# Hybrid two-layer decoder step: first norms wait for fewer loads; second-layer weights loaded in earlier stages

## The diff under test

The first stage: the norm of the sample rows waits for its gain row and goes ahead of the masking of `w_s`; three vector loads go to the sync engine's queue behind the projection weights. The softmax stage loads the second layer's convolution and gate weights. The attention stage loads its query, key and value weights into the memory of the prompt keys, once those are no longer read. The first norm of the second layer waits for its gain row alone.

```diff
@@ even_project, first block
-            loads = s2.sems("x vec ws pages")
+            loads = s2.sems("x g vec ws pages")
-            step = Chain(s2.sem("step"), "mask_ws turn_ws mixT square meansq rstd xn turn xT project gates "
+            step = Chain(s2.sem("step"), "square meansq rstd xn turn xT mask_ws turn_ws mixT project gates "
@@ sync
                     sp.dma_start(w[:, k, :], io["even_w_in"][k * P:(k + 1) * P, :]).then_inc(w_in[k], 16)
+                    sp.dma_start(b_sT[:], io["gmlp_b_s"].rearrange("g t -> t g")).then_inc(loads["vec"], 16)
+                    sp.dma_start(w00[:], io["gmlp_w_s"][:, 0, 0].partition_broadcast(NB)).then_inc(loads["vec"], 16)
+                    sp.dma_start(b0[:], io["gmlp_b_s"][:, 0].partition_broadcast(NB)).then_inc(loads["vec"], 16)
@@ scalar (the same three loads are taken out here)
-                act.dma_start(g_row[:], io["norm_g"][0, :].partition_broadcast(P)).then_inc(loads["vec"], 16)
+                act.dma_start(g_row[:], io["norm_g"][0, :].partition_broadcast(P)).then_inc(loads["g"], 16)
...
@@ vector
-                dve.wait_ge(loads["vec"], 7 * 16)
+                dve.wait_ge(loads["g"], 16)
                 step.wait(dve, "xn")
                 nc.vector.scalar_tensor_tensor(xs, xs, rstd[0:NB, :], g_row[0:NB, :], ALU.mult, ALU.mult).then_inc(step.sem, 1)
+                dve.wait_ge(loads["vec"], 6 * 16)
@@ decode_softmax, sync (ahead of the wait for the two stores)
+                small = keep["odd_small"]
+                sp.dma_start(keep["cb"][:], io["conv_b"].rearrange("(c p) -> p c", p=P)).then_inc(small, 16)
+                for j in range(4):
+                    sp.dma_start(keep["cw"][:, :, j], io["conv_w"][j, :].rearrange("(c p) -> p c", p=P)).then_inc(small, 16)
+                sp.dma_start(keep["w_gate"][:], io["odd_w_in"][:, 3 * CW:ODD_COLS].rearrange("(k p) c -> p k c", p=P)).then_inc(small, 16)
+                sp.dma_start(keep["b_if"][:, 0:CH], io["odd_b_i"].partition_broadcast(P)).then_inc(small, 16)
+                sp.dma_start(keep["b_if"][:, CH:2 * CH], io["odd_b_f"].partition_broadcast(P)).then_inc(small, 16)
@@ attend
-        KT = s.sb("KT", [P, HP, SEQ])
+        KT = keep["shared"][:].rearrange("p (h s) -> p h s", h=HP)
@@ sync, behind the last pages of cached values
+            sp.wait_ge(used, 2 * STEPS)
+            sp.wait_ge(maxed, STEPS)
+            for i, (n, landed) in enumerate((("w_q", keep["w_qk"]), ("w_k", keep["w_qk"]), ("w_v", keep["w_v"]))):
+                sp.dma_start(keep["shared"][:, 2 * D * i:2 * D * i + 2 * D].rearrange("p (h c e) -> p h c e", h=CH, c=2),
+                             io[n].rearrange("h (c p) e -> p h c e", p=P)).then_inc(landed, 16)
@@ mlstm (its own loads of wq, wk, wv, cb, cw, b_if and the gate columns are taken out)
+        wq, wk, wv = (keep["shared"][:, 2 * D * i:2 * D * i + 2 * D].rearrange("p (h c e) -> p h c e", h=CH, c=2) for i in range(3))
+        w_gate, cw, cb, b_if = (keep[n] for n in ("w_gate", "cw", "cb", "b_if"))
@@ gpsimd
-                pool.wait_ge(loads, 16 * 10)
-
+                wait_stage(pool, q["msq"], 0)
+                nc.gpsimd.tensor_tensor(rstd[:], msq[:], keep["minus_half"][:], ALU.pow).then_inc(q["rstd"], 1)
+                pool.wait_ge(loads, 16 * 2)
                 nc.gpsimd.tensor_tensor(ngh[:], ngh[:], keep["half"][:].to_broadcast([P, D]), ALU.mult).then_inc(const, 1)
...
-                norm(0)
@@ vector
-                dve.wait_ge(loads, 16 * 10)
-                dve.wait_ge(const, 10)
+                dve.wait_ge(g_in, 16)
...
                 mean_square(0)
                 normed(0)
+                dve.wait_ge(small_in, 16 * 8)
+                dve.wait_ge(const, 10)
@@ tensor, first tile (the sample rows' gates read w_gate too)
-                        pe.wait_ge(w_gate, 16)
+                        pe.wait_ge(small_in, 16 * 8)
-                        op = nc.tensor.matmul(B[2][:, 0:8], xT[:, k, :], w[:, k, GATES:GATES + 8], start=k == 0, stop=k == KC - 1)
+                        op = nc.tensor.matmul(B[2][:, 0:8], xT[:, k, :], w_gate[:, k, :], start=k == 0, stop=k == KC - 1)
```

More of the change, by code:

```diff
@@ L151, in _ @@
                     sp.dma_start(w[:, k, :], io["even_w_in"][k * P:(k + 1) * P, :]).then_inc(w_in[k], 16)
+                with nc.allow_non_contiguous_dma(reason="small vectors"):
+                    sp.dma_start(b_sT[:], io["gmlp_b_s"].rearrange("g t -> t g")).then_inc(loads["vec"], 16)
+                    sp.dma_start(w00[:], io["gmlp_w_s"][:, 0, 0].partition_broadcast(NB)).then_inc(loads["vec"], 16)
+                    sp.dma_start(b0[:], io["gmlp_b_s"][:, 0].partition_broadcast(NB)).then_inc(loads["vec"], 16)
                 sp.dma_start(pages[:], io["page_table"].rearrange("(o b) p -> o (b p)", o=1)).then_inc(loads["pages"], 16)
@@ L190, in _ @@
                                         fill=-NEG, base=0, pattern=[[1, P]], channel_multiplier=-1).then_inc(const, 1)
-                pool.wait_ge(loads["ws"], 16)
-                nc.gpsimd.affine_select(out=w_s_in[:], in_=w_s_in[:], compare_op=ALU.is_ge, fill=0.0, base=0,
-                                        pattern=[[0, BG], [-1, P]], channel_multiplier=1).then_inc(step.sem, 1)
                 step.wait(pool, "meansq")
@@ L197, in _ @@
                 nc.gpsimd.tensor_tensor(rstd[0:NB, :], msq[0:NB, :], keep["minus_half"][0:NB, :], ALU.pow).then_inc(step.sem, 1)
+                pool.wait_ge(loads["ws"], 16)
+                step.wait(pool, "mask_ws")
+                nc.gpsimd.affine_select(out=w_s_in[:], in_=w_s_in[:], compare_op=ALU.is_ge, fill=0.0, base=0,
+                                        pattern=[[0, BG], [-1, P]], channel_multiplier=1).then_inc(step.sem, 1)
                 step.wait(pool, "lnvar")
@@ L208, in _ @@
                 act.dma_start(b_f[:], io["even_b_f"].partition_broadcast(P)).then_inc(loads["vec"], 16)
[L209 to L212, removed]
+                act.wait_ge(loads["x"], 16)
+                nc.scalar.activation(xT[0][0:NB, :, :].rearrange("p a b -> p (a b)"), xs, ACT.Square, accum_out=ssq[0:NB, :]).then_inc(step.sem, 1)
+                step.wait(act, "xT")
+                nc.scalar.activation(xT[0][:, :, 0:NB], TR[0][:, 0:KC * NB].rearrange("p (k b) -> p k b", b=NB), ACT.Copy).then_inc(step.sem, 1)
                 step.wait(act, "mixT")
@@ L216, in _ @@
                 op.then_inc(step.sem, 1)
[L217 to L221, removed]
                 step.wait(act, "gates")
@@ L274, in _ @@
                 pe.wait_ge(const, 13)
+                step.wait(pe, "turn")
+                for k in range(KC):
+                    op = nc.tensor.transpose(TR[0][:, k * NB:(k + 1) * NB], xs[:, k * P:(k + 1) * P], keep["ident"][0:NB, 0:NB])
+                op.then_inc(step.sem, 1)
                 step.wait(pe, "turn_ws")
@@ L277, in _ @@
                     op = nc.tensor.transpose(TR[g // 4][:, (g % 4) * P:(g % 4 + 1) * P], w_s_in[:, g, :], keep["ident"][:])
[L278 to L281, removed]
                 op.then_inc(step.sem, 1)
@@ L1404, in mlstm @@
         s = Scope(nc, st, "ml")
[L1405 to L1410, removed]
+        w = s.sb("w", [P, KC, 3 * CW])
+        wq, wk, wv = (keep["shared"][:, 2 * D * i:2 * D * i + 2 * D].rearrange("p (h c e) -> p h c e", h=CH, c=2) for i in range(3))
+        vectors = keep["scores"][:].rearrange("p b h g -> p (b h g)")
+        g_row, ngh, skiph = (vectors[:, D * i:D * i + D] for i in range(3))
+        w_gate, cw, cb, b_if = (keep[n] for n in ("w_gate", "cw", "cb", "b_if"))
         bank_stack = st.enter_context(ExitStack())
@@ L1418, in mlstm @@
             s2 = Scope(nc, st2, "mp")
-            x = s2.sb("x", [P, D])
+            x = keep["shared"][:, 6 * D:7 * D]
             xT = s2.sb("xT", [P, KC, P])
@@ L1432, in mlstm @@
             smT = s2.sb("smT", [P, CH, P])
-            skx = s2.sb("skx", [P, D])
+            skx = vectors[:, 3 * D:4 * D]
             ssq, msq, rstd = (s2.sb(n, [P, 1]) for n in ("ssq", "msq", "rstd"))
@@ L1445, in mlstm @@
             loads, const = s2.sem("loads"), s2.sem("const")
-            w_gate, w_first, w_z, w_o, w_qk, w_v = (s2.sem(n) for n in ("w_gate", "w_first", "w_z", "w_o", "w_qk", "w_v"))
+            w_first, w_z, w_o = (s2.sem(n) for n in ("w_first", "w_z", "w_o"))
+            w_qk, w_v, small_in, g_in = keep["w_qk"], keep["w_v"], keep["odd_small"], s2.sem("g_in")
             wT_turned, wT_copied, g_made, g_ready = (s2.sem(n) for n in ("wT_turned", "wT_copied", "g_made", "g_ready"))
@@ L1479, in _ @@
                 sp.dma_start(x[:], io["h1"][0:P, :]).then_inc(ld["x"], 16)
[L1480 to L1483, removed]
                 for sem, lo, hi in ((w_first, 0, CW), (w_z, CW, 2 * CW), (w_o, 2 * CW, 3 * CW)):
@@ L1486, in _ @@
                         sp.dma_start(w[:, k, lo:hi], io["odd_w_in"][k * P:(k + 1) * P, lo:hi]).then_inc(sem, 16)
```

(18 more changed lines are left out.)

## What the kernel has to compute

```python
def even_mixer(h, g, w_in, ..., w_out, past):       # layer 0
    xn = rmsnorm(h, g)
    q, k, v, fg, za, u, vb, zb = _split(xn @ w_in, ...)          # 1024 -> 3592 columns
    att = fox_prompt(...) if past is None else fox_sample(...)   # 2048 prompt rows | 8 rows over 8 x 8192 cached keys
    yb = gelu(u) * gmlp_mix(layernorm(gelu(vb)), tril(w_s), b_s) * silu(zb)
    return h + concatenate([att * silu(za), yb], -1) @ w_out, ...

def mlstm_mixer(h, g, w_in, b_i, b_f, cw, cb, wq, wk, wv, ng, skip, w_out, ...):   # layer 1
    xn = rmsnorm(h, g)
    xc, z, o, ig, fg = _split(xn @ w_in, ...)                    # 1024 -> 3 x 1024 + 4 + 4 columns
    xconv = silu(causal_conv4(xc, cw, cb))
    q, k = headwise(xconv, wq), headwise(xconv, wk)              # four heads of 256
    v = headwise(xc, wv)
    hc = chunkwise_mlstm(q, k, v, ig + b_i, log_sigmoid(fg + b_f))
    y = (sigmoid(o) * headnorm(hc) * ng + skip * xconv) * silu(z)
    return h + y @ w_out, ...
# then a final rmsnorm of the prompt rows and of the 8 sample rows
```

## Baseline

| | us |
|---|---|
| median of three runs | 3551.62 |
| profiled execution, its own time | 3556.27 |
| its span in the trace | 3554.5 |
| TensorE busy | 3227.6 (91%) |
| VectorE busy | 2076.9 (58%) |
| ScalarE busy | 1054.4 (30%) |
| first prompt tile of layer 0: first load issued | 80.67 |
| softmax of the sample scores: first load issued on the sync engine | 966.63 |
| attention: first load issued | 1002.21 |
| last pair of cached value pages: issue ends | 2012.92 |
| last loads of the attention stage (sample rows) issued | 2037.89 to 2038.91 |
| second layer: first load issued | 2060.22 |

### One profiled run, no edit

The page is one execution under the profiler, slowest core; times in us unless marked ns, Lnnn a source line. Parts: engine busy times, 40 slices in busy tenths (PEclk is TensorE's granted clock), DMA queues, the critical chain, the costliest instruction groups (busy, mean ns, idle before and its releaser), DMA issues. The chain is left out here.

```text
span 3554.5 us, 44460 instructions
## 1 busy us (share of the span) xinstructions
PE 3227.6 (91%) x14057; PEld 1771.8 (50%) x14057; DVE 2076.9 (58%) x3076; ACT 1054.4 (30%) x2538; POOL 152.6 (4%) x280
## 2 busy tenths in 40 slices
PE   2999999999778888899989759999999999996998
PEld 0444444444443333333333346777677667763443
DVE  1778779778667676688877504344435434443324
ACT  1111111111145463465446213223232322221322
POOL 0000000000020000000000000000000000000000
PEclk8999999999879999999999969999999999998999
DMA  5566666666545544555655460000000000004463
GB/s 210 170 192 202 192 192 210 191 193 207 185 162 181 173 149 150 177 161 158 181 160 157 144 208 13 12 12 24 12 12 23 12 12 12 24 6 111 159 215 125
DMA packets 233121, 452.27 MB, mean 127 GB/s; under 512 B 37689, under 2 KB 61241, under 8 KB 231914
## 3 DMA queue, kind: packets, MB, share of 16 engines
q1 hardware_dynamic: 191210, 377.97, 34.5%
q0 software_dynamic: 11424, 38.28, 3.2%
q10 hardware_dynamic: 30320, 34.15, 3.0%
HBM read 394.32 MB, written 55.98 MB: 127 GB/s over the span
## 5 line engine op out<-in xcount | busy, mean ns | idle before, releaser
L524 PE MATMUL ep_PJ<-ep_w,ep_xT 128*128 128x512 f32 x1792 | 782.1, 595 | 10.4 <-ACT ep_xT L384 10.4
L524 PEld LDWEIGHTS ep_PJ<-ep_w,ep_xT 128*128 128x128 f32 x1792 | 337.7, 191 | 420.4 <-issue 414.0
L1805 PE MATMUL mb_B<-ml_w,mp_xT 128*128 128x512 f32 x1024 | 446.4, 594 | 0.0
L445 DVE TENSOR_TENSOR ep_kpage<-ep_kpage,ep_q_bc 128x1024 f32<-128x1024 f32 x256 | 311.1, 1215 | 130.8 <-DMA ep_kpage<-in_cache_k_dram 130.3
L1049 ACT ACTIVATE at_vpage<-at_vpage,g_scores 128x64 f32<-128x64 f32 x1008 | 253.0, 337 | 264.2 <-DMA at_vpage<-in_cache_v_dram 264.2
L453 DVE TENSOR_REDUCE g_scores<-ep_kpage 128x1024 f32 (+1 forms) x256 | 311.2, 1216 | 11.6 <-DVE ep_kpage L445 3.3
L1146 DVE TENSOR_TENSOR at_acc<-at_acc,at_vpage 128x1024 f32<-128x1024 f32 x240 | 293.7, 1224 | 23.4 <-ACT at_vpage L1049 14.0
L1805 PEld LDWEIGHTS mb_B<-ml_w,mp_xT 128*128 128x128 f32 x1024 | 192.0, 190 | 230.1 <-issue 229.6
L1093 DVE TENSOR_REDUCE at_mpart<-at_S 128x2 f32<-128x1024 f32 (+3 forms) x160 | 170.2, 1064 | 207.5 <-PE at_S L1221 131.9
L1818 PE MATMUL mb_B<-mp_xT,ml_w 128*128 128x128 f32 x2048 | 253.9, 290 | 0.0
L1818 PEld LDWEIGHTS mb_B<-mp_xT,ml_w 128*128 128x128 f32 x2048 | 251.5, 206 | 0.0
(11 more groups left out here) (483 smaller groups left out, 3468.4 us busy)
## 6 DMA issues: line engine op xcount, KB each, us to landing
ep_kpage<-in_cache_k_dram SPq DMA_DIRECT2D x512, 256.0 KB, 3.0
at_vpage<-in_cache_v_dram SPq DMA_DIRECT2D x512, 256.0 KB, 3.0
ep_w<-in_even_w_in_dram SPq DMA_DIRECT2D x8, 1796.0 KB, 26.6
ml_w<-in_odd_w_in_dram SPq DMA_DIRECT2D x24, 512.0 KB, 16.1
ep_x<-in_x_prompt_dram SPq DMA_DIRECT2D x16, 512.0 KB
scratch_mix<-ep_mixed SPq DMA_DIRECT2D x16, 512.0 KB, 3.0
at_xh<-in_x_prompt_dram POOLq DMA_DIRECT2D x32, 256.0 KB, 3.4
at_stage<-scratch_mix POOLq DMA_DIRECT2D x32, 256.0 KB, 3.7
```

Of the source, the lines that this page charges most:

```text
L445: nc.vector.tensor_tensor(kpage[i][:], kpage[i][:], q_bc[r][:].unsqueeze(1).to_broadcast([P, 2, AW]), ALU.mult).then_inc(pr[i], 1)
L524: op = nc.tensor.matmul(BANK[name][:], xT[r][:, k, :], w[:, k, COL[name]:COL[name] + 512], start=k == 0, stop=k == KC - 1)
L1805: op = nc.tensor.matmul(B[banks[m]][:], xT[:, k, :], w[:, k, col + 512 * m:col + 512 * m + 512], start=k == 0, stop=k == KC - 1)
```

## A guess before measuring

TensorE, busy 91% of the span, was to keep its stages' bodies, with gains only at two starts where it stands still: 3551.6 - 16.5 - 26.5 + 3 = 3511.6 us, predicted as 3512, range 3498 to 3528.

## Measured

Faster: a run takes 1.4% less time than it did.

| | us |
|---|---|
| before, median of the runs beside it | 3548.19 (3544.26 to 3555.75, four runs) |
| after, median | 3500.73 (3495.98 to 3505.86, four runs) |
| ratio of after to before | 0.9864, 95% interval 0.9840 to 0.9888 |
| profiled execution of after, its own time | 3498.78 |
| its span in the trace | 3497.1 (before 3554.5) |

The kernel became 47.5 us faster by the medians (the interval allows 40 to 57), where the forecast's sum takes 40.0 off. The two traces lie 57.4 us apart; the profiled execution of before (3556.27 us) is longer than all four timed ones.

The account below looks back on a forecast made before the run.

Parts of the forecast that it names:

- First stage, forecast 16.5 us: Start of first stage: norm no longer held by last tiny vector load, projection ends about 46 us instead of 63.5; 16.5 us off.
- Second layer, forecast 26.5 us: Second layer's start: weights in place, norm hidden beneath product G, first wide projection at 2088.1 instead of 2114.82; 26.5 us off.
- What is added, forecast 3 us: Softmax stage: eight small loads hold the queue some 24 us, up to the stage's end; 3 us added to attention's start.
- The forecast's warning: Ahead of attention: four-byte loads take 38 us again and first stage gains nothing, 3563 us; chance of slower 0.02.

## Afterwards

### Why the prediction was right, and where its terms missed

The change made the kernel 47.5 us faster by the medians (3548.19 to 3500.73 us, ratio 0.9864, 0.9840 to 0.9888). The main cause is that two starts, in which TensorE stood still, became shorter: the first stage by 16.2 us and the second layer by 29.7 us, the latter being 28.9 us until its first wide projection and 0.8 us within it. Each was measured alone: the first stage's change gave 20 us (ratio 0.9944, 13 to 27 us), the second layer's 30.5 us by the ratio (0.9914, 24 to 37 us) and 28.1 by the medians. The measured 3500.7 us lies only 2.7 us above the low end of the stated range, 3498 to 3528 us, because two terms of the sum missed the same way.

**First stage, forecast 16.5 us.** The prediction held that the norm of the sample rows waited for a tiny load that no one needed yet, and that without the wait the projection would be bound by its weights' arrival, until about 46 us. It ended at 47.3, and the next stage's first load came 16.2 us sooner. The weights' transfer did not change; TensorE's waits now name it. That the wait alone is the cause, and not the new order or the moved loads, is shown: with only the semaphore split the norm began at 21.20 us instead of 6.62, and the stage ended 0.7 us later (ratio to before 0.9949). The missing 1.3 us of the end are TensorE's clock: the last group of matmuls took 3.2 us (44.14 to 47.33), mostly at the lower level (granted clock 0.59), where an earlier group at the upper level took 1.9. This is not fixed by the change: with the same first stage, and only the query, key and value weights loaded late, the last group ran at 1.00 and took 1.9 us, and the next stage's first load came at 63.15 us instead of 64.51. The 16.5 us were in part luck. They were the difference of 17.5 less 1 us for the page numbers and three small loads behind the weights. Those cost nothing, as the rest of the stage took 17.2 us instead of 17.1, and the clock took a little more than the 1 us instead.

**Second layer, forecast 26.5 us, measured 29.7.** The prediction held that product G would begin as soon as the layer does and that the norm would hide beneath it. Both came true; the first wide projection started 25.7 us after the layer's first load instead of 54.6. The term was mis-sized in four places. TensorE's first turn came 2.3 us after the first load and not 0.3. From there G was ready in 20.4 us (2034.90 to 2055.26) and not 22.7. Behind G the copy and the gate columns took 3.0 us and not 4.9; in the kernel before, the gate columns came after 11 us of idle TensorE, at its lower clock level, and took 3.55 us, while soon behind G they took 1.92. The projection behind them took 16.16 us instead of 16.95, which the sum had not counted at all. (The forecast's own steps, 2114.82 - 2088.1, give 26.7 and not 26.5.) The 2.3 us in G come without the change too: G took 22.6 to 22.7 us in four kernels and 20.2 to 20.6 in three, and the shortest, 20.2, was in a kernel whose second layer is that of before. The same groups of matmuls took longer in the one set, 6.37 us instead of 5.41 for the first 16 of G's products, and the granted clock was lower there (0.72 before, 0.80 after). So some 2 us of the second layer's gain go with the clock of the profiled executions and are luck for the forecast.

**Which part of the second layer's change carries it.** Neither carries the whole by itself. With the weights early and the small loads late, the wide projection started at 56.9 us, no sooner than before. With the small loads early and the weights late it started at 38.4 us, 16.2 sooner. Both together, 28.9. Loads that are early save only what the latest chain gives up, and here the small loads fed several: they were waited for by the norm (38 us), they held ScalarE, which copies for G, at its queue (14.8 us before, 27.5 us with the weights early), and through the halving of two rows they held TensorE's gate columns. With the norm's wait alone taken away the start was 4.4 us shorter in the trace (ratio 0.9981), since TensorE then waited for the halved rows.

**What is added, forecast 3 us, measured nothing.** The failed step is that the eight small loads "should hold [the queue] for some 24 us, up to the stage's end". The forecast gave no row for the 24 us; in the kernel before, seven of the eight loads had held ScalarE for 16.7 us, beside 12 MB of weights. In the softmax stage the big transfer was over, and the eight issues took 4.9 us and ended 15 us before the stage did. With them the softmax stage lasted 33.4, 35.5 and 36.1 us in three kernels, without them 33.9 to 36.4 in five. The forecast's warning, that these loads would push attention back by 38 us, did not happen for the same reason.

**The remainder.** The two starts make 45.9 us. The traces differ by 57.4, and 7.8 of the other 11.5 us lie in attention (1035.7 to 1027.9 us), 2.2 in the softmax stage, 1.8 in the prompt projection. In eight kernels attention took either 1034.7 to 1035.9 us or 1027.9 to 1030.0, and the groups do not follow the change: with the first stage's change alone, which does not touch attention, it took 1028.6; with the keys in the new memory and the weights loaded behind them, but the small loads late, 1035.9. What they do follow is TensorE's granted clock: over attention's first 200 us it was 0.89 to 0.90 in the four longer ones and 0.92 to 0.94 in the four shorter. TensorE's busy time in attention fell from 920.4 to 915.3 us for the same 4688 matmuls. So the new memory and the loads are not shown to shorten it. What sets the clock there, chance or when the stage starts, stays open; the medians, 47.5 us apart with an interval of 40 to 57, neither need it nor rule it out.

### What to carry to other kernels

At each stage's start, write down for the first big matmul every chain that leads to it, with its end: here G, the norm, the halved rows and the issue queue of the engine that copies. An earlier load saves only down to the next chain, so parts that are worth 16 and 0 us alone can be worth 29 together; and one semaphore for all small loads gives every consumer the latest of them, while a wait for the one row that was needed let the first norm start at 21.2 us instead of 44.6 with no load moved. Loads in four-byte pieces belong in an earlier stage, on a queue whose engine has nothing to do and behind no large transfer.

### What the hardware showed that was not expected

- Four loads of 4 KB each, in four-byte pieces, held the engine that issued them for 27.5 us beside the stream of projection weights, for 14.8 us in the kernel before, and for 2.75 us in the softmax stage, when the large transfer before them had nearly ended. The issue time belongs to the surroundings, not to the load. It grew from 14.8 to 27.5 us when the query and key weights no longer went ahead of the projection weights; why, no run here tells apart.
- A load of 0.2 KB behind 14 MB on the sync queue held that queue for 29.6 us, against 9.3 us on the scalar queue before; only the order of what is needed behind it makes that harmless.
- TensorE's lower clock level nearly doubles the short groups that follow an idle stretch (0.59 to 1.06 us for one matmul of 512 columns in the first stage). Where a change takes the idle stretch away, the level can go with it: of the second layer's 29.7 us, 1.6 lie in the gate columns and 0.8 in the first projection.
- The level also differs between executions at the same place. The last group of the first stage took 3.2 us in one kernel and 1.9 in another with the same first stage, and product G took 20.2 or 22.7 us in two kernels with the same second layer. A trace of one execution therefore carries a few microseconds that belong to no change.
